# Split single-pass products in the second block's mixer projections, panels in two slots, longer expert rows

## The chip, the cores and the metric

One core of a Trainium2 chip runs the whole program. The metric is the device time of one execution in microseconds (us), as the median of the runs. Engines are named as in the profile: PE is TensorE, DVE VectorE, ACT ScalarE, POOL GpSimd, and SP (SyncE) issues nearly all transfers. A matrix product with fp32 operands leaves two MATMUL records in the trace, one with operands rounded to fp32r leaves one.

## What is computed

256 rows of 1024 fp32 values go through two blocks. The first has a hybrid attention mixer and a mixture of 32 experts, the second two layers, each with a mixer and a convolutional FFN.

```python
def moe_ffn(h, router_w, router_b, w1, b1, w2, b2):
    ...
        hb = xb @ w1[e] + b1[e]
    ...
        return ((u + 1.0) * glu) @ w2[e] + b2[e]

def even_mixer(x, w_in, w_out, rel_bias):
    h = x @ w_in
    q_r, k_r, v_r, g_r, q_d, k_d, v_d = jnp.split(h, list(EVEN_SPLITS), axis=-1)
    y_r = retention(...)
    y_r = merge_heads(head_norm(y_r)) * jax.nn.silu(g_r.astype(jnp.float32))
    y_d = merge_heads(dilated_attention(...))
    y = jnp.concatenate([y_r, y_d], axis=-1).astype(x.dtype)
    return y @ w_out

def odd_mixer(x, w_in, gate_b, conv_w, w_out):
    h = x @ w_in
    qk, v, o, gates = jnp.split(h, list(ODD_SPLITS), axis=-1)
    qk = jax.nn.silu(causal_dwconv(qk, conv_w))
    ...
    y = mlstm(...)
    y = merge_heads(y) * jax.nn.sigmoid(o.astype(jnp.float32))
    return y.astype(x.dtype) @ w_out

def second_block(x, ...):
    for layer in range(DEPTH_2):
        mix = even_mixer(...) if layer % 2 == 0 else odd_mixer(...)
        x = layer_norm(DEEPNORM_ALPHA * x + mix, ln_g[layer, 0], ln_b[layer, 0])
        ffn = conv_ffn(x, ffn_w_up[layer], ffn_conv_w[layer], ffn_conv_b[layer], ffn_w_down[layer])
        x = layer_norm(DEEPNORM_ALPHA * x + ffn, ln_g[layer, 1], ln_b[layer, 1])
    return x
```

## The kernel before

Each engine runs its own instruction stream, and semaphores tie them together. The work of the mixers is a list of numbered jobs, written out by hand: PE computes job n into a PSUM bank (`run_job`), and ACT or DVE, whichever the job names, empties it (`empty_job`). All engines walk the list in the same order, so whatever is put into one engine's `empty_job` stands there between the neighbouring jobs.

The weights of the projections come in panels of 1024 by 512 (2 MB), each in one of four slots of a ring, slot q % 4 for panel q. SP loads a panel as soon as the last job of the panel four before it has run (L850). The FFN's inputs lie in two of these slots as well (L860, L866).

The projections in the second block have four kinds of jobs. A `b_feature` or `conv` job (L1499) multiplies 128 columns of a panel, as the stationary operand, with the transposed rows: 8 products of 256 columns. A `b_token` job (L1504) and a `mix_out_b` job (L1531) multiply 128 rows, as the stationary operand, with a whole panel: 8 products of 512. All of these are fp32. There are 32, 14 and 8 jobs of these kinds.

In the odd layer 16 convs follow the row spreads (L1550). DVE empties a conv in four steps (L2211, three of L2213), ACT takes a tanh of the result (L1022), and one job later DVE makes the last product (L2100, `finish_conv`). Between them stand score jobs (L1556), the first after eight convs, the fifth after all 16.

The FFN of the second block already runs on split operands: ACT copies a weight to an fp32r tile (L1222, L1227), DVE subtracts it from the original (L2547, L2552), and PE adds three products per chunk, high by high, high by low and low by high (L1931, L1943). The first of these splits stand in ACT's stream just ahead of the output projection (`first_hi`).

An expert has eight chunks of w1 (128 by 2048, 1 MB, rows of 8 KB) and eight of w2 (0.5 MB, rows of 4 KB), one buffer each. SP loads the next expert's chunk when the present one's has been used (`load_expert`, L811, L814); the hidden products are L1746, the output's L1770. The gathered rows and the hidden values are transposed on PE, 128 columns at a time (L1723, L1764).

The bias table of the even layer's attention is built by a store of 1.5 MB to DRAM (L883) and two skewed reads of it (L890), which SP issues after the first four panels. DVE adds a mask to it (L2490).

## Time and profile before

| | us |
|---|---|
| median of 3 runs (2230.53 to 2280.92) | 2233.08 |
| profiled execution | 2232.53 |
| its span | 2230.7 |
| experts | about 441 to 1441 |
| even mixer, output projection, layer norm | 1441 to 1636 |
| FFN of the even layer | 1636 to 1822 |
| odd mixer, output projection, layer norm | 1822 to 2027 |
| FFN of the odd layer | 2027 to 2214 |

The mean granted clock of TensorE is 0.974 of its full speed. The first table of the page gives each engine's share: PE 94%, DVE 31%, ACT 20%. Those are averages over stages with different limits, so each stage has to be read by itself, with the chain of waits and a table of windows.

### The profile page before, as it was taken

To read this page: it belongs to the slowest core of one execution; us is meant where nothing else is said; L and a number is where in the kernel's file an instruction comes from. 1 tells how busy PE (TensorE), PEld (TensorE's weight loads), DVE (VectorE), ACT (ScalarE), POOL (GpSimd) and SP (SyncE) were. 2 spreads that over 40 slices of the span, in tenths; PEclk is the share of its full clock that TensorE was granted. 3 is DMA by queue.
4 is the path that set the end of the run, shared out by engine and by line. 5 is a ranking of instruction groups with operands and counts; after the bars stand their busy time and mean duration, and the time that the engine had idled before them with its cause. 6 is when DMAs were issued, how large, how long until landed. Compare 5 with 4: busy or idle time off the path is not lost.

```text
span 2230.7 us, 29842 instructions
## 1 busy us (share of the span) xinstructions
PE 2091.8 (94%) x10964; PEld 1191.7 (53%) x10965; DVE 701.3 (31%) x1479; ACT 448.3 (20%) x874; POOL 0.2 (0%) x4
## 2 busy tenths in 40 slices
PE   6999989899989999999999999899999999999997
PEld 3767757433333333322222333366489986748996
DVE  2223223311111111111111111213357753525776
ACT  1322230100000000000000000112245431114443
POOL 0000000000000000000000000000000000000000
PEclk8999989899989999999999999999999999999999
DMA  9244663489988999999999989963166545432652
GB/s 352 91 161 179 227 191 137 201 360 417 417 313 329 417 417 417 417 416 417 417 416 417 417 333 418 389 155 124 32 176 191 176 135 132 151 104 86 196 170 84
DMA packets 225886, 590.97 MB, mean 265 GB/s; under 512 B 14667, under 2 KB 114562, under 8 KB 189860
## 3 DMA queue, kind: packets, MB, share of 16 engines
q1 hardware_dynamic: 223804, 587.69, 71.1%
q10 hardware_dynamic: 2024, 2.46, 0.4%
q8 instruction: 42, 0.69, 0.1%
q14 instruction: 16, 0.13, 0.0%
HBM read 587.48 MB, written 2.62 MB: 265 GB/s over the span
## 4 chain that ended last, share of the span: by engine, by line
PE 76%; DMA 9%; SPq 7%; DVE 3%; issue 2%; ACT 2%; ACTq 0%; DVEq 0%
PE psum L1746 13%; PE psum L1931 11%; DMA lower<-in_exp_w 8%; PE psum L1397 7%; PE psum L1770 7%; PE psum L1943 5%; PE psum L1499 5%; SPq L814 5%; PE psum L1504 5%; PE psum L1531 2%; PE psum L1790 2%; PE psum L1714 2%; SPq L811 2%; PE psum L1478 2%; PE psum L1484 1%
## 5 line engine op out<-in xcount | busy, mean ns | idle before, releaser
L1746 PE MATMUL psum<-lower,upper 128*64 128x512 f32 x2176 | 492.7, 602 | 28.8 <-DMA lower<-in_exp_w 28.8
L1746 PEld LDWEIGHTS psum<-lower,upper 128*64 128x64 f32 x2176 | 147.7, 137 | 373.1 <-issue 288.4
L1931 PEld LDWEIGHTS psum<-rounded 128*128 128x128 f32 x2112 | 258.6, 189 | 3.4
L1931 PE MATMUL psum<-rounded 128*128 128x256 f32 x2112 | 260.1, 283 | 0.0
L1770 PE MATMUL psum<-upper 128*64 128x512 f32 x1088 | 240.5, 595 | 8.0 <-ACT upper L1166 8.0
L2392 DVE TENSOR_SCALAR upper<-psum 128x512 f32<-128x512 f32 x34 | 23.5, 692 | 700.3 <-PE psum L1746 698.6
L1397 PE MATMUL psum<-upper,lower 128*128 128x256 f32 (+1 forms) x880 | 167.7, 392 | 4.1 <-ACT upper L961 4.1
L1770 PEld LDWEIGHTS psum<-upper 128*64 128x64 f32 x1088 | 75.3, 137 | 152.6 <-issue 137.0
L1397 PEld LDWEIGHTS psum<-upper,lower 128*128 128x128 f32 (+1 forms) x880 | 130.2, 175 | 37.1 <-issue 12.4
L1943 PE MATMUL psum<-rounded 128*128 128x512 f32 x528 | 128.8, 392 | 2.4 <-DVE rounded L2588 2.4
L1161 ACT ACTIVATE upper<-upper 128x512 f32<-128x512 f32 x32 | 20.2, 630 | 506.1 <-DVE upper L2392 506.1
L1499 PE MATMUL psum<-upper,lower 128*128 128x256 f32 x512 | 113.8, 381 | 1.2 <-DVE upper L2189 1.1
L2547 DVE TENSOR_TENSOR rounded<-lower,rounded 128x1024 fp32r<-128x1024 f32 x88 | 107.1, 1222 | 6.1 <-ACT rounded L1222 3.5
L1943 PEld LDWEIGHTS psum<-rounded 128*128 128x128 f32 x528 | 96.0, 188 | 22.0 <-DVE rounded L2588 3.2
L1499 PEld LDWEIGHTS psum<-upper,lower 128*128 128x128 f32 x512 | 96.2, 190 | 16.2 <-ACT upper L1079 1.3
L1504 PE MATMUL psum<-lower,upper 128*128 128x512 f32 x224 | 102.1, 611 | 1.4 <-ACT upper L1079 1.4
L1222 ACT ACTIVATE rounded<-lower 128x1024 fp32r<-128x1024 f32 x88 | 91.4, 1046 | 0.0
L1504 PEld LDWEIGHTS psum<-lower,upper 128*128 128x128 f32 x224 | 43.2, 196 | 53.0 <-issue 51.3
L1790 PE MATMUL psum<-upper 64*128 64x512 f32 x280 | 69.6, 614 | 0.8 <-ACT upper L1187 0.8
L1714 PE MATMUL psum<-upper 128*64 128x512 f32 x264 | 63.8, 605 | 0.0
L1187 ACT ACTIVATE upper<-psum 128x512 f32<-128x512 f32 x32 | 19.1, 597 | 216.1 <-PE psum L1770 216.1
L1334 PE MATMUL psum<-lower 128*128 128x512 f32 x86 | 45.2, 678 | 15.9 <-DMA lower<-in_const_a 8.3
(374 smaller groups left out, 1777.4 us busy)
## 6 DMA issues: line engine op xcount, KB each, us to landing
lower<-in_exp_w SPq DMA_DIRECT2D x256, 1024.0 KB, 17.0
upper<-in_exp_w SPq DMA_DIRECT2D x256, 512.0 KB, 17.5
lower<-in_ffn_w_up SPq DMA_DIRECT2D x88, 512.0 KB, 5.3
lower<-in_mod_w SPq DMA_DIRECT2D x12, 2048.0 KB, 10.3
lower<-in_w_in SPq DMA_DIRECT2D x12, 2048.0 KB, 9.1
lower<-in_ffn_w_down SPq DMA_DIRECT2D x44, 512.0 KB, 5.7
lower<-in_odd_w_in SPq DMA_DIRECT2D x8, 2048.0 KB, 11.6
lower<-in_even_w_in SPq DMA_DIRECT2D x7, 2048.0 KB, 11.7
```

The lines of the kernel that those rows point to most:

```text
L814: sp.dma_start(w2[k], expert_row("exp_w2", e, slice(P * k, P * k + P))).then_inc(w2_in[k], 16)
L1222: act.activation(rounded(up_parts[b][0][:, at]), ring[ffn_panels[layer][b] % 4][:, at], ACT.Copy).then_inc(up_hi_ready, 1)
L1397: ins = pe.matmul(o[m * half:m * half + m, 0:T], w[:, k, start:start + m], hT[:, k, :], start=(k == 0), stop=(k == KD - 1), tile_position= ...
L1499: ins = pe.matmul(o[:, 0:T], w[:, k, jb["start"]:jb["start"] + P], xT[:, k, :], start=(k == 0), stop=(k == KD - 1))
L1504: ins = pe.matmul(o[:, :], xT[:, k, P * jb["tile"]:P * jb["tile"] + P], w[:, k, :], start=(k == 0), stop=(k == KD - 1))
L1714: ins = pe.matmul(bank[6][64 * half:64 * half + 64], select[:, i, :], h2[:, i, 512 * half:512 * half + 512], start=(i == 0), stop=(i == NT ...
L1746: ins = pe.matmul(bank[first_bank + r // 2][64 * half:64 * half + 64], rows, w1[k][:, 512 * r:512 * r + 512], start=False, stop=(k == W1_O ...
L1770: ins = pe.matmul(o[64 * half:64 * half + 64], rows[:, k % 4, 64 * (k // 4):64 * (k // 4) + 64], w2[k][:, 512 * half:512 * half + 512], st ...
L1790: ins = pe.matmul(bank[2 * i + half], matrix[rows_, P * i:P * i + P], y[rows_, :], start=False, stop=True, skip_group_check=True)
L1931: ins = pe.matmul(bank[4 + b][:, T * g:T * g + T], w[:, g, k, :], x[:, k, :], start=(k == m == 0), stop=(k == KD - 1 and m == 2))
L1943: ins = pe.matmul(bank[2 * i + half], h[:, P * i:P * i + P], w[:, 512 * half:512 * half + 512], start=False, stop=True, skip_group_check=True)
L2547: return dve.tensor_tensor(rounded(up_parts[b][1][:, at]), ring[ffn_panels[layer][b] % 4][:, at], rounded(up_parts[b][0][:, at]).bitcast(F ...
```

## The change

Three things change. First, all 54 projection jobs of the second block use three single-pass fp32r products for each fp32 one. A panel is split in four pieces of 128 by 1024: ACT writes the rounded part to one of four tiles (`split_hi`), DVE replaces the panel by the remainder (`split_lo`). 76 pieces are split; `split_at` says in which job's `empty_job` each stands, two jobs ahead of its first use (twenty for the output projection), but not before the last use of the piece four before. The transposed rows are split likewise in four quarters of 512 columns. Second, panels have only two slots, since the other two hold the split tiles; the FFN's inputs move to the areas of the bias table and of the scores, and wait for the attention to end. The order of several steps changes with it: the mask is added to the bias table after the first token jobs, retention's norm comes ahead of the gate tokens, the output projection goes by halves, and `first_hi` stands two jobs later. Third, an expert's chunks are loaded in pairs, with two rows of the weight in a partition's row (16 KB of w1, 8 KB of w2), 4 and 4 transfers instead of 8 and 8; the transposes take every second column.

```diff
+        def of_chunk(v, k):
+
+            at = 2 * P * (k // 2)
+            return v[:, at:at + 2 * P].rearrange("q (p s) -> q s p", s=2)[:, k % 2, :]
...
+        for m, pc in enumerate(pieces):
+            if m in (0, 1, first_odd_piece, first_odd_piece + 1):
+                continue
+            ahead = 20 if jobs[pc["first"]]["kind"] == "mix_out_b" else 2
+            at = pc["first"] - ahead
+            if m >= 4:
+                at = max(at, pieces[m - 4]["last"] + (pieces[m - 4]["used"] is None))
+            if m in (first_odd_piece + 2, first_odd_piece + 3):
+                at = job_og
+            split_at.setdefault(max(at, n_jobs + 4), []).append(m)
...
-            def expert_row(name, e, rows_):
+            def expert_rows(name, e, j):
                 which = slice(e, e + 1) if isinstance(e, int) else bass.ds(e, 1)
-                return a[name][0, which, rows_, :].rearrange("o p n -> (o p) n")
-
-            def load_expert(e, wait_chunk, wait_output):
+                return a[name][0, which, 2 * P * j:2 * P * j + 2 * P, :].rearrange("o (p s) n -> (o p) (s n)", s=2)
+
+            def load_expert(e, wait_pair, wait_output):
...
                 for n, k in enumerate(W1_ORDER):
-                    wait_chunk(n)
+                    if n % 2:
+                        continue
+                    wait_pair(n + 1)
...
-                if q - n_panels < 4:
-
-                    sp.wait_ge(w1_used, N_EXP * KD)
...
+                if held_before[q] is None:
+
+                    sp.wait_ge(w1_used, (N_EXP - 1) * KD + 2 if panel_slot[q] == 1 else N_EXP * KD)
                 else:
-                    sp.wait_ge(job_done, last_job[q - 4] + 1)
...
+                    sp.wait_ge(job_done, last_job[held_before[q]] + 1)
...
-            for q in range(n_panels, n_panels + 4):
+            for q in range(n_panels, n_panels + 2):
                 load_panel(q)
 
             sp.wait_ge(bias_row_ready, 1)
...
+            def split_hi(m):
+
+                pc = pieces[m]
+                act.wait_ge(slot_in[panel_slot[pc["panel"]]], panel_full[pc["panel"]])
+                if m >= 4:
+                    wait_piece_free(act, m - 4)
+                w, hi = piece_views(m)
+                act.activation(rounded(hi), w, ACT.Copy).then_inc(w_hi_ready, 1)
...
             def empty_job(n):
                 jb = jobs[n]
+                if n >= n_jobs:
+                    for m in split_at.get(n, ()):
+                        split_hi(m)
...
-            for n in range(even_end, even_mix_end):
-                if n == job_mix0:
-
-                    act.wait_ge(job_done, job_mix0)
...
+            for n in range(job_mix0, even_mix_end):
+                if n == job_mix0 + 2:
                     first_hi(0)
                 empty_job(n)
...
                     for k in range(KD):
-                        ins = pe.matmul(o[:, 0:T], w[:, k, jb["start"]:jb["start"] + P], xT[:, k, :],
-                                        start=(k == 0), stop=(k == KD - 1))
+                        if m == 0 and k % 2 == 0:
+                            pe.wait_ge(x_lo_ready, k // 2 + 1)
+                        for t, (w, x) in enumerate(((hi, x_h), (hi, x_l), (lo, x_h))):
+                            ins = pe.matmul(o[:, 0:T], w[:, k, :], x[:, k, :],
+                                            start=(k == t == 0), stop=(k == KD - 1 and t == 2))
...
-                    ins = pe.transpose(bank[7][:, P * j:P * j + P], xg[:, P * j:P * j + P], ident)
+                    ins = pe.transpose(bank[7][:, P * j:P * j + P], of_chunk(xg, j), ident)
...
+            def split_lo(m):
+
+                dve.wait_ge(w_hi_ready, m + 1)
+                w, hi = piece_views(m)
+                dve.tensor_tensor(rounded(w), w, rounded(hi).bitcast(F32), ALU.subtract).then_inc(w_lo_ready, 1)
...
             def empty_job(n):
                 jb = jobs[n]
+                if n >= n_jobs:
+                    for m in split_at.get(n, ()):
+                        split_lo(m)
+                if n == job_gr - 1:
+                    normalize_retention()
```

ACT's row of steps at the start of the conv stage before: L1017 are the last exponentials after the row spreads, L1018 a small one, L1022 the tanh of a conv, and L1079 empties another job's bank.

```order
L1017 ACTIVATE upper<-upper 128x128
L1017 ACTIVATE upper<-upper 128x256
L1018 ACTIVATE upper<-upper 128x8
L1022 ACTIVATE upper<-upper 128x256 x11
L1079 ACTIVATE upper<-psum 128x128
L1022 ACTIVATE upper<-upper 128x256 x2
```

The same place now, where L1081 is `split_hi`, L1114 and L1115 the exponentials and L1119 the tanh.

```order
L1114 ACTIVATE upper<-upper 128x128
L1114 ACTIVATE upper<-upper 128x256
L1115 ACTIVATE upper<-upper 128x8
L1081 ACTIVATE rounded_ring<-ring 128x1024
L1119 ACTIVATE upper<-upper 128x256
L1081 ACTIVATE rounded_ring<-ring 128x1024
L1119 ACTIVATE upper<-upper 128x256
```

Between two tanh steps there is now one copy of a piece of a panel, and one stands ahead of the first.

DVE's row of steps there before: the four steps that empty a conv (L2211, L2213), then the last product of the conv before (L2100).

```order
L2211 TENSOR_SCALAR upper<-psum,lower 128x256
L2213 SCALAR_TENSOR_TENSOR upper<-psum,lower,upper 128x255
L2213 SCALAR_TENSOR_TENSOR upper<-psum,lower,upper 128x254
L2213 SCALAR_TENSOR_TENSOR upper<-psum,lower,upper 128x253
L2100 SCALAR_TENSOR_TENSOR upper<-upper 128x256
L2211 TENSOR_SCALAR upper<-psum,lower 128x256
```

The same place now, where L2267 is `split_lo`, L2389 and L2391 are the four steps and L2240 the last product.

```order
L2267 TENSOR_TENSOR rounded_ring<-ring,rounded_ring 128x8x128
L2389 TENSOR_SCALAR upper<-psum,lower 128x256
L2391 SCALAR_TENSOR_TENSOR upper<-psum,lower,upper 128x255
L2391 SCALAR_TENSOR_TENSOR upper<-psum,lower,upper 128x254
L2391 SCALAR_TENSOR_TENSOR upper<-psum,lower,upper 128x253
L2240 SCALAR_TENSOR_TENSOR upper<-upper 128x256
L2267 TENSOR_TENSOR rounded_ring<-ring,rounded_ring 128x8x128
L2389 TENSOR_SCALAR upper<-psum,lower 128x256
```

The subtraction for a later conv now stands ahead of the four steps of each conv.

ACT's row of steps at the even layer's output projection before: the four turned quarters (L1079, 256 wide), the first five splits of the FFN (L1222, L1227), and then the four output jobs (L1079, 512 wide) and the layer norm's roots (L1271).

```order
L1079 ACTIVATE upper<-psum 128x256 x4
L1222 ACTIVATE rounded<-lower 128x1024 x4
L1227 ACTIVATE rounded<-lower 128x1024
L1079 ACTIVATE upper<-psum 128x512 x4
L1271 ACTIVATE upper<-upper 128x1 x2
```

The same place now, where L1176 empties the output jobs, L1081 splits pieces of the second panel, L1319 and L1324 are the FFN's first five splits, and L1378 is the roots.

```order
L1176 ACTIVATE upper<-psum 128x512
L1081 ACTIVATE rounded_ring<-ring 128x1024 x3
L1176 ACTIVATE upper<-psum 128x512
L1319 ACTIVATE rounded<-upper 128x1024 x4
L1324 ACTIVATE rounded<-upper 128x1024
L1081 ACTIVATE rounded_ring<-ring 128x1024
L1176 ACTIVATE upper<-psum 128x512 x2
L1378 ACT_TABLE_LOAD
L1378 ACTIVATE upper<-upper 128x1 x2
```

The last piece of the second panel has come to stand behind the five splits of the FFN, and a table load ahead of the roots.

## Rows read from the trace of the kernel before

**Rows 1.** The page: the chain that ended last, share of the span by engine.

```profile
PE 76%; DMA 9%; SPq 7%; DVE 3%; issue 2%; ACT 2%; ACTq 0%; DVEq 0%
```

**Rows 2.** That chain in the experts: start us, us, what.

```profile
686.76 13.89 PE psum L1746 x64
...
714.01 13.89 PE psum L1746 x64
...
868.84 24.62 DMA lower<-in_exp_w
...
1232.23 24.80 DMA lower<-in_exp_w
```

**Rows 3.** Windows: us, PE, PEld, DVE, ACT, POOL busy, granted clock, DMA share, GB/s.

```profile
320.00:330.00 10.00, 6.95 (x38) 4.18 (x38) 0.58 (x2) 5.44 (x24) 0.00 (x0) 0.67 1.03 303
...
686.00:850.00 164.00, 162.50 (x824) 55.85 (x816) 27.55 (x63) 14.53 (x24) 0.00 (x0) 1.00 0.99 406
850.00:1264.00 414.00, 381.98 (x1868) 122.73 (x1864) 61.74 (x136) 33.10 (x55) 0.00 (x0) 1.00 1.02 417
...
1874.00:1905.00 31.00, 27.87 (x130) 24.24 (x129) 21.30 (x48) 6.20 (x17) 0.00 (x0) 1.00 0.60 148
```

**Rows 4.** The chain that ended last in the second block.

```profile
1488.18 13.80 PE psum L1504 x32
...
1584.24 1.28 ACT L1259
1586.09 2.15 DVE upper L2521 x8
...
1647.13 2.78 PE psum L1943 x12
1649.90 5.75 PE psum L1931 x48
...
1874.01 27.84 PE psum L1499 x128
```

**Rows 5.** Timeline of PE, first and fifth score job: start, us, [idle before].

```profile
1904.97 0.68 PE L1556 MATMUL psum<-upper 128*128 128x128 f32 x4 [3.13 <-DVE upper L2100]
...
1939.46 0.68 PE L1556 MATMUL psum<-upper 128*128 128x128 f32 x4 [2.27 <-DVE upper L2100]
```

**Rows 6.** Groups by line, 1440 to 2231 us, and transposes of 440 to 1440.

```profile
L2547 DVE TENSOR_TENSOR rounded<-lower,rounded 128x1024 fp32r<-128x1024 f32 x88 | 107.1, 1222 | 6.1 <-ACT rounded L1222 3.5
L1222 ACT ACTIVATE rounded<-lower 128x1024 fp32r<-128x1024 f32 x88 | 91.4, 1046 | 0.0
L2490 DVE TENSOR_TENSOR upper<-upper 128x3072 f32<-128x3072 f32 x1 | 3.4, 3359 | 28.3 <-DMA upper<-bias_rows 28.3
...
L1764 PEld LDWEIGHTS psum<-lower,upper 128*128 128x128 f32 x136 | 14.3, 141 | 4.7 <-DVE upper L2400 4.2
```

**Rows 7.** Timelines of ACT and DVE in the conv stage.

```profile
1880.14 0.40 ACT L1022 ACTIVATE upper<-upper 128x256 f32<-128x256 f32 x1
...
1884.61 0.48 DVE L2211 TENSOR_SCALAR upper<-psum,lower 128x256 f32<-128x256 f32 x1 [1.08 <-PE psum L1499]
1885.13 1.52 DVE L2213 SCALAR_TENSOR_TENSOR upper<-psum,lower,upper 128x255 f32<-128x255 f32 x3
1886.56 0.42 DVE L2100 SCALAR_TENSOR_TENSOR upper<-upper 128x256 f32<-128x256 f32 x1
```

**Rows 8.** Timeline of SP's queue at the bias table; landing of the panels (L850).

```profile
1437.45 5.55 SPq L883 DMA_DIRECT2D bias_rows<-upper  x1
1481.17 1.01 SPq L890 DMA_DIRECT2D upper<-bias_rows  x2
...
DMA to landing us min/median/max: 7.6/10.7/19.6
```

**Rows 9.** Transfers from 876 to 891 us (w1) and from 894 to 902 (w2).

```profile
DMA packets 866, 6.31 MB, mean 421 GB/s; under 512 B 96, under 2 KB 96, under 8 KB 96
...
DMA packets 901, 3.28 MB, mean 410 GB/s; under 512 B 101, under 2 KB 101, under 8 KB 901
```

More of the change, by code:

```diff
@@ L629, in program @@
-            panel_full.append(slot_total[q % 4])
+            slot_total[panel_slot[q]] += {"branch": 16 if pl[1:] == (1,) else 32}.get(pl[0], 16)
+            panel_full.append(slot_total[panel_slot[q]])
+        pieces, pieces_of = [], {}
+        piece_total = 0
+        for n, jb in enumerate(jobs):
+            if n < n_jobs or jb["kind"] not in ("b_feature", "conv", "b_token", "mix_out_b"):
+                continue
+            q = jb["panels"][0]
+            if jb["kind"] in ("b_feature", "conv"):
+                pieces_of[n] = [len(pieces)]
+                pieces.append(dict(panel=q, part=jb["start"] // P, rows=False, first=n, last=n, used=None))
+            elif jb["tile"] == 0:
+                pieces_of[n] = list(range(len(pieces), len(pieces) + 4))
+                for m in jb.get("chunks", range(4)):
+                    pieces.append(dict(panel=q, part=m, rows=True, first=n, used=None))
+            else:
+                pieces_of[n] = next(pieces_of[m] for m in range(n - 1, 0, -1) if q in jobs[m]["panels"])
+                for m, piece in enumerate(pieces_of[n]):
+                    pieces[piece]["last"] = n
+                    if m < 3:
+                        piece_total += 1
+                        pieces[piece]["used"] = piece_total
@@ new lines, in program @@
+        first_odd_piece = next(m for m, pc in enumerate(pieces) if pc["panel"] > gp)
+        split_at = {}
+        for m, pc in enumerate(pieces):
[8 more added lines that the diff above has]
+            split_at.setdefault(max(at, n_jobs + 4), []).append(m)
```

311 lines of the change are left out of this document (203 added, 108 removed).

## The prediction

> **What bounds the kernel now.** I read the chain that ended last first: three quarters of the span is TensorE (PE), and after it come the loads of expert weights [rows 1]. Then I read that chain stretch by stretch, since the two halves of the change fall on stretches with different limits.
>
> The experts run in two modes. Until about 868 us each takes 27.25 us, the distance of two L1746 pieces, and PE waits for nothing; from 868.84 to 1232.23 twelve take 363.4 us, 30.3 each, and the chain passes through the load of weights [rows 2]. The 16 DMA engines show a share of 0.99 to 1.02 and up to 417 GB/s from 686 on [rows 3]: the transfers run without a pause from there to 1257 (1232.23 + 24.80), some 18.8 experts, and what a transfer saves anywhere in it is saved at its end, since PE until 868 only used up the lead of the loads.
>
> In the second block PE sets the pace nearly everywhere. A feature or conv job (16 records of L1499) takes 27.84/8 = 3.48 us, a token job (16 records of L1504) 6.90 us, a job of the output projection, of the same products, about as much [rows 4]. ScalarE (ACT) and VectorE (DVE) are much idler, but in the conv stage DVE is already busy 21.3 of 31 us [rows 3], and PE waits for it twice, 3.13 us before the first and 2.27 us before the fifth score job [rows 5].
>
> **Part 1, the products.** The FFN has the same three-product form: 48 products of 256 columns in 5.75 us, 0.120 us each, and 12 of 512 in 2.78 us, 0.231 us each [rows 4]. A feature or conv job becomes 24 products: 2.88 us, 0.60 less. A token or output job becomes 24 of 512: 5.54 us, 1.36 less. 32 × 0.60 + 14 × 1.36 + 8 × 1.36 = 49 us less on PE. That is what PE gives back if nothing new makes it wait.
>
> **Part 2, the price on ACT and DVE.** 76 quarter panels are split, each by a copy on ACT and a subtraction on DVE; the FFN's same steps take 1.05 and 1.22 us on average [rows 6]. That is 80 us of ACT and 93 us of DVE, in some 340 us of the two mixers, where both were idle most of the time. By busy time it fits; by order it need not, since a split stands on each engine's queue between steps that wait for one another. So I followed the order, job by job, with these durations; where I say below how late a piece comes, it is an estimate from that.
>
> *Conv stage.* On ACT the copy for conv n+3 stands behind the tanh of conv n, which waits for DVE's four steps on conv n; on DVE the subtraction for conv n+3 stands ahead of the four steps of conv n+1 and waits for that copy. So one lap is a closed chain, whatever PE does: four steps, 1884.61 to 1886.65, 2.04; tanh 0.3 to 0.4; copy 1.05; subtraction 1.22, less 0.09 by which DVE's next step starts before the last has ended (1886.56 against 1886.65); two hand-overs of 0.04 [rows 6, 7]. Sum 4.6 us a conv, against 3.48 before and 2.88 of products. The start is late too: the exponentials (they end at 1880.1, where the first tanh starts, 6.1 us after the row spreads end at 1874.0 [rows 4, 7]) stand ahead of the copy that releases the first four steps: 6.1 + 1.0 + 1.2 + 2.04 = 10.4 us to the end of the first four steps, then 15 laps, 69; for the score steps between I take half of what 1904.97 to 1939.46 [rows 5] holds above eight convs (34.5 − 27.8 = 6.7, bounds 0 and 6.7), 3.4; then the four pieces of the next token panel, split between the last tanh and the last product of DVE: 4 × 1.2 + 1.0 = 5.9, and 0.5 for that step. 89 to 93 us from the row spreads to the fifth score job; before it was 65.5. I take +26, bounds +14 (half of the pieces find a gap) and +28.
>
> *Rest of the odd layer.* Four value tokens −5.4, their first pieces being split behind the FFN. Four o tokens −5.4, with one piece late by 1.4 and another wait of about 1: −3. Output: four jobs −5.4, but the last quarter of the second panel is copied on ACT behind the five first FFN copies (4 × 1.0 + 1.04 = 5.0, then 1.04 + 1.2 for itself = 7.2, against 4.2 of products that PE has meanwhile): +3, so −2.4. Two slots cost nothing here: one comes free four laps, 18 us, before the next panel's first split, and a panel lands in 7.6 to 19.6 us [rows 8]; without that cover each of four panels would add up to 10. Odd layer: +26 − 5.4 − 3 − 2.4 = **+15**, bounds +3 and +22.
>
> *Even layer.* Features of q, k and the first tokens: 8 × 0.60 + 2 × 1.36 = −7.5. Ahead of the first product a quarter of the rows must be copied and subtracted, half of a piece each, about +1. The third panel may now be loaded only when the first is used up (about 1472), and on SyncE (SP) it stands behind the bias store and its two reads. The store landed at 1481.2 with four panels ahead of it [rows 8]; with two ahead, 4 MB or 10 us less at 417 GB/s, at 1471; a panel takes 7.6 to 19.6 us to land; PE needs it at 1484: 0 to +7, I take +1. In the middle (first scores to the second v_r token), the DVE step on the bias table, 3.36 us [rows 6], hidden beside the features until now, comes into the row ahead of the first maximum; and of the pieces five stand behind exponentials or sums of the attention and come 0.7 to 3.4 us late, about 5 together: 8 × 0.60 + 2 × 1.36 = −7.5 + 3.4 + 5 = +1. At the end: two g tokens and four output jobs −8.1; the norm of retention is moved ahead of the g tokens, which takes the table load and eight steps off the chain, 1.28 + 2.15 = −3.4 [rows 4], but three subtractions now stand there on DVE, +3.7; g pieces behind exponentials +2.2; last output quarter behind the FFN copies +3; the layer norm's root now pays a table load, 1.28: −1.3. The FFN's first inputs, which SP now issues only when the attention has ended (about 1584), have the whole output projection to land in: nothing. Even layer: −7.5 + 1 + 1 + 1 − 1.3 = **−6**, bounds −14 and +3.
>
> **Part 3, longer expert rows.** In 15 us of w1 alone 770 long packets of 8 KB went by, in 8 us of w2 alone 800 of 4 KB [rows 9]: 16 × 15 / 770 = 0.312 us of an engine and 16 × 8 / 800 = 0.160. Two of 4 KB would be 0.320, so 8 ns of each packet are fixed. Per expert 64 fewer packets an engine (32 of w1, 32 of w2): 0.5 us of 30.3; × 18.8 = −10. Against that a pair of chunks is awaited and released together, later by one chunk (13.89 / 8 = 1.74 us of products) at the start and at the end of the stretch: +3.5. I take **−7**, bounds −10 (the later release is hidden) and +3.5 (rows still go out in 8 KB packets).
>
> The Trainium skill, page DMA: Bandwidth & Descriptors, section Where 436 GB/s comes from, puts the ports' ceiling at 435 GB/s. An estimate from it: 12.6 MB in 28.9 us, so at the very best 1.4 us an expert, −26 in all; the 417 GB/s of the trace is already 96% of that.
>
> The transposes now read every second column as the stationary operand. No row shows such a load. Eight loads an expert of 141 ns [rows 6] lie between: nothing, or double, 1.1 us in each of the 13 experts that PE paces, +15. Less than nothing is excluded, since as many columns are loaded. I take 0: all of it is fp32, as before.
>
> **The sum.** The profiled execution took 2232.5 us (its span and 1.8 around it), 0.6 under the median of the three runs. 2232.5 − 7 − 6 + 15 = 2234.5; I say **2234**, that is, no change. Its own range is 2218 to 2250.
>
> **Rivals.**
> 1. *PE keeps the pace.* The splits find gaps and ACT and DVE never end last: 2232.5 − 49 − 7 = 2176. For it: both engines are under half busy; against it: the closed lap of the conv stage, which needs no busy engine. One layer hidden and not the other gives 2195 to 2218.
> 2. *The longer rows cost.* Strided loads at double price and no gain of bandwidth: 2234 + 10 + 15 = 2259.
> 3. *TensorE's clock falls where it now waits.* In the conv stage PE would work 2.88 of 4.6 us. In 320 to 330 us, busy 6.95 of 10, the granted clock was 0.67; where it was busy 382 of 414 us between waits for weights (850 to 1264) it was 1.00 [rows 3]; nothing here shows 62% in short gaps. At 1.2 GHz a conv takes 5.75 us, more than the lap: 16 × 1.1 = +18; in the even middle eight features and two tokens grow by 8 × 2.88 + 2 × 5.54 = 34, of which some 8 are waits now: +26. 2234 + 44 = **2278**, slower than before by 2%. It decides from a mean granted clock of 2.88/4.6 = 0.62 in the conv stage.
> 4. *The change doesn't do what it says:* long rows go out in short packets, 2234 + 10 = 2244; within the forecast's range.
>
> The Trainium skill, page TensorE: Matmul & The Clock Gate, section Loop structure matters more than you think, speaks against this change: a loop nest that waits between its products loses the clock, one that keeps them dense doesn't. By that rule rival 3 holds; the row at 320 agrees with it, the experts' row doesn't yet.
>
> **How the numbers follow.** Forecast 0.55 (rival 4 in it). Between it and rival 1, 0.13. Rival 1, 0.11. Rival 2, 0.10. Rival 3, 0.11, of which about 0.03 for one stage alone, near 2255. A measurement of this kernel can tell some 2% (45 us) from no change: faster 0.11, slower 0.09 (rival 3 whole, and its neighbourhood), same 0.80. From 2195 to 2270 some 0.2 is left out: rival 1 below, rival 3 above.
>
> **What would show it.** Conv stage: starts of the tanh steps 4.6 us apart (3.45 to 3.6 if rival 1 holds), the chain there on ACT and DVE, PE busy about two thirds, clock 1.00. L1499's and L1504's successors at 0.12 and 0.23 us a product. Experts in the DMA stretch 29.6 to 29.8 us each, 420 to 427 GB/s, packets of 16 KB. Transposes' weight loads at 141 ns. Even mixer 6 us shorter, odd mixer 15 longer. The prediction fails if the lap is shorter than 4.2 us (a step that I took as ordered isn't), or if the clock in either mixer leaves 1.00.

## The result, and the profile after

The changed kernel takes 2244.59 us (median of 6 runs, 2241.01 to 2250.29), the kernel before 2233.77 beside it (6 runs). Two of these six, 2280.92 and 3102.31 us, lie far above the rest and are left out of the ratio. The ratio is 1.006, with a 95% interval of 1.0046 to 1.0073: 0.6% slower. Against the limit of 2% this is no change. The forecast was 2234, range 2195 to 2270.

The profiled execution took 2245.19 us, its span is 2243.4, against 2232.53 and 2230.7 before. Cut at events that both kernels have, read from the timelines of PE:

| stretch | before, us | after, us | difference | predicted |
|---|---|---|---|---|
| start to the first feature product | 1460.3 | 1455.8 | −4.5 | −6 |
| features to the first FFN | 175.3 | 170.8 | −4.5 | −7 |
| first FFN to the end of the row spreads | 238.4 | 231.6 | −6.8 | −5.4 |
| row spreads to the fifth score job | 65.5 | 98.9 | +33.4 | +26 |
| fifth score job to the second FFN | 87.7 | 82.8 | −4.9 | −5.4 |
| second FFN to the end | 203.6 | 203.5 | 0 | 0 |

The +1 that the prediction put ahead of the first feature product stands in the first row here. A stretch before an FFN ends with the last residual product ahead of it. One stretch of 99 us costs more than all the others give back. First the experts, in the windows view of after:

```profile
686.00:850.00 164.00, 162.58 (x818) 57.22 (x816) 27.52 (x63) 14.04 (x24) 0.00 (x0) 1.00 0.98 410
850.00:1264.00 414.00, 385.50 (x1906) 131.02 (x1904) 62.82 (x139) 33.91 (x56) 0.00 (x0) 1.00 1.01 426
```

Against [rows 3] the engines are as full (share 1.01) and carry 426 instead of 417 GB/s. From 879.64 to 1235.79 twelve experts start, 29.68 us each; before it was 30.30, from 877.42 to 1240.98. The stretch of experts as a whole is 6.6 us shorter; the first block, which the change doesn't touch, is 1.5 us longer in this execution. That is scatter: in the profiles of the changed kernel and its variants below the first expert's products start between 437.6 and 442.7 us. The split of the rows ahead of the first feature product adds the remaining 0.6.

The groups of after, with busy time, mean ns, and the idle time before with what ended it:

```profile
L2267 DVE TENSOR_TENSOR rounded_ring<-ring,rounded_ring 128x1024 fp32r<-128x1024 f32 x76 | 91.3, 1223 | 87.5 <-ACT rounded_ring L1081 86.1
L1081 ACT ACTIVATE rounded_ring<-ring 128x1024 fp32r<-128x1024 f32 x76 | 77.7, 1049 | 30.9 <-PE psum L1509 15.8
L1904 PEld LDWEIGHTS psum<-lower,upper 128*128 128x128 f32 x136 | 18.8, 207 | 4.7 <-DVE upper L2578 4.2
```

The splits cost what the FFN's cost [rows 6], and DVE sat idle 87.5 us ahead of its subtractions, 86.1 of them until a copy of ACT. That ACT waits for DVE in turn shows in the conv stage. The last row is the transposes' weight load over every second column: 207 ns, 141 before.

Now the conv stage. ACT's timeline in after: L1119 is the tanh of a conv, L1081 the copy of a piece. The convs are counted from 1.

```profile
1872.18 0.42 ACT L1119 ACTIVATE upper<-upper 128x256 f32<-128x256 f32 x1 [3.23 <-DVE upper L2391]
1872.51 1.04 ACT L1081 ACTIVATE rounded_ring<-ring 128x1024 fp32r<-128x1024 f32 x1
1876.79 0.42 ACT L1119 ACTIVATE upper<-upper 128x256 f32<-128x256 f32 x1 [3.24 <-DVE upper L2391]
...
1881.39 0.42 ACT L1119 ACTIVATE upper<-upper 128x256 f32<-128x256 f32 x1 [3.23 <-DVE upper L2391]
...
1902.28 0.42 ACT L1119 ACTIVATE upper<-upper 128x256 f32<-128x256 f32 x1 [3.24 <-DVE upper L2391]
...
1913.86 0.42 ACT L1119 ACTIVATE upper<-upper 128x256 f32<-128x256 f32 x1 [10.22 <-DVE upper L2391]
...
1936.88 0.42 ACT L1119 ACTIVATE upper<-upper 128x256 f32<-128x256 f32 x1 [2.69 <-DVE upper L2391]
1937.21 1.99 ACT L1081 ACTIVATE rounded_ring<-ring 128x1024 fp32r<-128x1024 f32 x2
1947.22 0.42 ACT L1119 ACTIVATE upper<-upper 128x256 f32<-128x256 f32 x1 [8.02 <-DVE upper L2391]
```

The first starts are 4.61 and 4.60 us apart: the closed lap. But 1902.28 to 1913.86 is 11.6, and 1936.88 to 1947.22 is 10.3. What PE did there, in its timeline (L1643 conv products, L1696 score jobs):

```profile
1884.16 3.10 PE L1643 MATMUL psum<-rounded_ring 128*128 128x256 f32 x24 [1.49 <-DVE rounded_ring L2267]
...
1905.39 1.19 PE L1696 MATMUL psum<-upper 128*128 128x128 f32 x4 [8.91 <-DVE upper L2240]
1906.23 8.35 PE L1643 MATMUL psum<-rounded_ring 128*128 128x256 f32 x48
...
1921.92 4.56 PE L1643 MATMUL psum<-rounded_ring 128*128 128x256 f32 x24 [2.07 <-DVE rounded_ring L2267]
...
1939.65 5.46 PE L1643 MATMUL psum<-rounded_ring 128*128 128x256 f32 x24 [3.58 <-DVE rounded_ring L2267]
...
1957.03 1.19 PE L1696 MATMUL psum<-upper 128*128 128x128 f32 x4 [7.75 <-DVE upper L2240]
```

PE waits 8.91 us for the last product of conv 8, and only behind that score job come the convs 9 and 10, though their subtractions had ended at 1900.2 and 1904.8: PE takes the jobs in the order of the list, so the chain drains and fills again. The two convs then take 8.35 us where two of the even layer's features take 5.94. The windows say why; the first line is of the kernel before, the others are of after:

```profile
1872.00:1940.00 68.00, 62.60 (x296) 54.30 (x296) 45.82 (x115) 10.13 (x28) 0.00 (x0) 1.00 0.49 135
...
1856.00:1905.00 49.00, 29.60 (x202) 27.64 (x200) 34.38 (x63) 17.18 (x28) 0.00 (x0) 0.89 0.49 126
1905.00:1958.00 53.00, 36.37 (x223) 34.65 (x223) 34.41 (x73) 13.41 (x21) 0.00 (x0) 0.79 0.32 82
1875.00:1895.00 20.00, 13.99 (x110) 13.30 (x110) 15.07 (x28) 5.46 (x8) 0.00 (x0) 1.00 0.40 106
1905.00:1915.00 10.00, 9.61 (x55) 9.59 (x56) 2.95 (x10) 1.14 (x2) 0.00 (x0) 0.67 0.06 19
```

With gaps of 1.5 us in each 4.6 the granted clock was 1.00 from 1875 to 1895, that is 2.4 GHz; behind the wait of 8.91 us it was 0.67 over ten microseconds, a mixture of 1.2 and 2.4 GHz. Over the two halves of the stage it was 0.89 and 0.79, against 1.00 in the kernel before.

The start of the stage, in the chain that ended last:

```profile
1844.45 13.76 DMA ring<-in_odd_w_in
...
1858.23 1.06 ACT rounded_ring L1081
```

The panel of the first convs was issued when the job ahead had used up its slot, at 1844.45, and landed at 1858.21, when PE was done with the row spreads (1858.15). The copy of its first piece came then. DVE's timeline there:

```profile
1859.32 1.23 DVE L2267 TENSOR_TENSOR rounded_ring<-ring,rounded_ring 128x1024 fp32r<-128x1024 f32 x1 [1.27 <-ACT rounded_ring L1081]
...
1860.99 1.21 DVE L2267 TENSOR_TENSOR rounded_ring<-ring,rounded_ring 128x1024 fp32r<-128x1024 f32 x1
```

The first two subtractions stand between the steps that empty the row spreads, ahead of the maxima that the exponentials wait for. So the exponentials are late by DVE's 1.27 us of waiting for that copy and by some 2.3 us of the two subtractions themselves.

### The profile page after: what moved, and what is told of

The parts are those of the page before. It is cut to its first block and busy times, and to the rows that moved or that the text cites. A ratio compares the mean times of both kernels' runs of the same rounds, so it can differ in the third digit from the quotient of the medians.

```text
span 2243.4 us, 29843 instructions
## 1 busy us (share of the span) xinstructions
PE 2057.5 (92%) x11396; PEld 1245.0 (55%) x11397; DVE 798.9 (36%) x1572; ACT 533.2 (24%) x968; POOL 0.2 (0%) x4
## 5 line engine op out<-in xcount | busy, mean ns | idle before, releaser
L1886 PE MATMUL psum<-ring,upper 128*64 128x512 f32 x2176 | 486.2, 601 | 25.6 <-DMA ring<-in_exp_w 25.6
L1886 PEld LDWEIGHTS psum<-ring,upper 128*64 128x64 f32 x2176 | 152.2, 138 | 358.9 <-issue 304.9
L1536 PE MATMUL psum<-upper,ring 128*128 128x256 f32 (+1 forms) x880 | 166.2, 388 | 4.5 <-ACT upper L1031 4.5
L1536 PEld LDWEIGHTS psum<-upper,ring 128*128 128x128 f32 (+1 forms) x880 | 129.3, 173 | 37.3 <-issue 12.0
L1509 PE MATMUL psum<-rounded_ring 128*128 128x512 f32 x528 | 134.1, 412 | 12.2 <-DVE rounded_ring L2267 7.1
L1643 PE MATMUL psum<-rounded_ring 128*128 128x256 f32 x768 | 108.1, 305 | 27.0 <-DVE rounded_ring L2267 25.1
L1509 PEld LDWEIGHTS psum<-rounded_ring 128*128 128x128 f32 x528 | 103.5, 199 | 36.0 <-DVE rounded_ring L2267 6.5
L2267 DVE TENSOR_TENSOR rounded_ring<-ring,rounded_ring 128x1024 fp32r<-128x1024 f32 x76 | 91.3, 1223 | 87.5 <-ACT rounded_ring L1081 86.1
L1643 PEld LDWEIGHTS psum<-rounded_ring 128*128 128x128 f32 x768 | 104.2, 212 | 31.5 <-issue 29.8
L2715 DVE TENSOR_TENSOR rounded<-upper,rounded 128x1024 fp32r<-128x1024 f32 x88 | 107.0, 1222 | 2.6
L1319 ACT ACTIVATE rounded<-upper 128x1024 fp32r<-128x1024 f32 x88 | 91.4, 1045 | 0.0
L1081 ACT ACTIVATE rounded_ring<-ring 128x1024 fp32r<-128x1024 f32 x76 | 77.7, 1049 | 30.9 <-PE psum L1509 15.8
## 6 DMA issues: line engine op xcount, KB each, us to landing
ring<-in_mod_w SPq DMA_DIRECT2D x12, 2048.0 KB, 10.3
```

The costliest lines, as they stand in the source:

```text
L1081: act.activation(rounded(hi), w, ACT.Copy).then_inc(w_hi_ready, 1)
L1319: act.activation(rounded(up_parts[b][0][:, at]), ffn_in[b][:, at], ACT.Copy).then_inc(up_hi_ready, 1)
L1509: ins = pe.matmul(o[:, :], x[:, k, at], w[:, kk, :], start=first, stop=last or not fresh, skip_group_check=not fresh)
L1536: ins = pe.matmul(o[m * half:m * half + m, 0:T], w[:, k, start:start + m], hT[:, k, :], start=(k == 0), stop=(k == KD - 1), tile_position= ...
L1643: ins = pe.matmul(o[:, 0:T], w[:, k, :], x[:, k, :], start=(k == t == 0), stop=(k == KD - 1 and t == 2))
L1886: ins = pe.matmul(bank[first_bank + r // 2][64 * half:64 * half + 64], rows, w1[k][:, 512 * r:512 * r + 512], start=False, stop=(k == W1_O ...
```

## The experiments

**Whose order?** Here the pieces of a conv are split three jobs ahead of it instead of two.

```diff
-ahead = 20 if jobs[pc["first"]]["kind"] == "mix_out_b" else 2
+ahead = {"mix_out_b": 20, "conv": 3}.get(jobs[pc["first"]]["kind"], 2)
```

> Convs' pieces are split three jobs ahead of their first use instead of two; nothing else changes. If the order of the steps closes the lap (tanh of conv n, then copy, then subtraction, then the four steps of conv n+1), splitting further ahead changes nothing: laps stay 4.6 us and the time stays within 3 us of the changed kernel's 2244. If pieces merely come too late, the laps fall towards 3.6 us and the time to about 2228.

Measured: 2243.25 us (10 runs), ratio 1.0047, interval 1.0033 to 1.006. The first tanh steps start at 1871.99, 1876.60, 1881.20, 1885.80: still 4.60. An earlier split moves no lap of the first half; from row spreads to fifth score it is 94.2 us instead of 98.9, the gain lying in the second half, where the score jobs stand between.

**Taking the subtraction out of the lap.** On DVE, a piece's subtraction stands behind the conv's own four steps instead of ahead of them.

```diff
-                if n >= n_jobs:
+                behind = jb["kind"] == "conv" or len(unfinished) > 0
+                if n >= n_jobs and not behind:
                     for m in split_at.get(n, ()):
                         split_lo(m)
...
+                if n >= n_jobs and behind and jb["kind"] != "conv":
+                    for m in split_at.get(n, ()):
+                        split_lo(m)
...
                     unfinished.append(n)
+                    for m in split_at.get(n, ()):
+                        split_lo(m)
```

> In the conv stage VectorE's subtraction stands behind the conv's own steps instead of ahead of them; as much work on every engine. If the order closes the lap, a lap is now VectorE's own work, 2.04 + 0.42 + 1.14 = 3.6 us, the fifth score job comes some 18 us earlier, and the time is about 2226 (2218 to 2232). If it is the amount of split work that costs, nothing changes: 2244.

Measured: 2245.54 us (4 runs), ratio 1.0062, interval 1.0037 to 1.0086. A miss by 19.5 us, and the most useful run. PE's timeline of this kernel:

```profile
1879.48 3.10 PE L1643 MATMUL psum<-rounded_ring 128*128 128x256 f32 x24 [0.32 <-DVE rounded_ring L2267]
1882.90 3.10 PE L1643 MATMUL psum<-rounded_ring 128*128 128x256 f32 x24 [0.32 <-DVE rounded_ring L2267]
...
1893.43 1.19 PE L1696 MATMUL psum<-upper 128*128 128x128 f32 x4 [4.02 <-DVE upper L2240]
...
1914.16 5.35 PE L1643 MATMUL psum<-rounded_ring 128*128 128x256 f32 x24 [3.66 <-DVE rounded_ring L2267]
...
1922.86 4.53 PE L1643 MATMUL psum<-rounded_ring 128*128 128x256 f32 x24 [2.91 <-DVE rounded_ring L2267]
```

In the first half the lap is 3.42 us (1879.48 to 1882.90; 3.6 expected), as the theory of the closed lap wants. In the second half it is 7.9 to 8.7 (8.70 from 1914.16 to 1922.86), and first to fifth score takes 61.0 us instead of 51.6. Two *jobs* ahead is two convs ahead only where the jobs are convs; with a score job between, it is one conv, and then the subtraction for the next conv waits for the steps of this one: another closed chain, through PE.

**Two convs ahead.** The same kernel, but pieces of a conv are placed two convs ahead, whatever stands between.

```diff
+            if jobs[pc["first"]]["kind"] == "conv" and jobs[pc["first"]]["order"] >= 2:
+                at = next(k for k, other in enumerate(jobs)
+                          if other["kind"] == "conv" and other["order"] == jobs[pc["first"]]["order"] - 2)
```

> As with the subtraction behind the conv's steps, but each conv's piece is split two convs ahead instead of two jobs ahead (in the second half of the convs two jobs ahead is only one conv). Theory: there, split and conv wait for one another, which ate the gain of the first half. Then all laps are 3.4 us and the fifth score job stands about 80 us after the row spreads instead of 98.9: 2227 (2222 to 2233). If the second half is slow for PE's lower clock alone, its laps stay near 8 us and the time at 2243.

Measured: 2218.55 us (4 runs), ratio 0.9934, interval 0.9909 to 0.996, better than expected. Row spreads to fifth score 73.5 us. PE's timeline here:

```profile
1879.66 3.11 PE L1646 MATMUL psum<-rounded_ring 128*128 128x256 f32 x24 [0.30 <-DVE rounded_ring L2270]
1883.08 3.11 PE L1646 MATMUL psum<-rounded_ring 128*128 128x256 f32 x24 [0.31 <-DVE rounded_ring L2270]
...
1914.39 3.11 PE L1646 MATMUL psum<-rounded_ring 128*128 128x256 f32 x24
...
1929.62 0.95 PE L1699 MATMUL psum<-upper 128*128 128x128 f32 x4 [2.84 <-DVE upper L2243]
```

This order, with no operation added or removed, is worth 26 us by the medians against the changed kernel, and 25.3 of the stage's loss of 33.4 us: most of that loss was the order's. The subtraction behind the conv's steps alone gave nothing; the greater distance without it was tried only as three jobs, for 1.3 us by the medians.

**The conv stage in fp32.** The 16 convs use fp32 products on the panels, as before; the other jobs stay split. This undoes one part of the change.

```diff
-            if n < n_jobs or jb["kind"] not in ("b_feature", "conv", "b_token", "mix_out_b"):
+            if n < n_jobs or jb["kind"] not in ("b_feature", "b_token", "mix_out_b"):
...
-                elif kind in ("b_feature", "conv"):
+                elif kind == "conv":
+                    w = ring[panel_slot[jb["panels"][0]]].rearrange("p (k n) -> p k n", k=KD)
+                    for k in range(KD):
+                        ins = pe.matmul(o[:, 0:T], w[:, k, jb["start"]:jb["start"] + P], xT[:, k, :],
+                                        start=(k == 0), stop=(k == KD - 1))
+                elif kind == "b_feature":
```

> The 16 convs of the odd layer are fp32 products from the panel again, with no pieces of theirs split; everything else as in the changed kernel, two slots too. If the closed lap is what the odd layer lost, the stage from the row spreads to the fifth score job falls from 98.9 to about 66 to 70 us and the time to about 2213 (2208 to 2219), faster than the kernel before. If panels in two slots are what costs, they still do: above 2230.

Measured: 2221.47 us (5 runs), ratio 0.9943, interval 0.9923 to 0.9964. The gain on the changed kernel is 23 us, 8 less than expected. The first and the fifth score job, and the two convs behind the first, in PE's timeline:

```profile
1890.20 0.68 PE L1701 MATMUL psum<-upper 128*128 128x128 f32 x4 [3.13 <-DVE upper L2245]
1890.72 8.76 PE L1638 MATMUL psum<-upper,ring 128*128 128x256 f32 x32
...
1931.87 1.19 PE L1701 MATMUL psum<-upper 128*128 128x128 f32 x4 [7.76 <-DVE upper L2245]
```

The first wait is back at the 3.13 of [rows 5]; the second is not, 7.76 against 2.27: four pieces of the next token panel still stand on DVE ahead of the last product. The stage takes 75.0 us against 65.5 before. For the first panel of the convs PE waits 0.74 us here. Behind the first score job, after the same wait, two convs take 8.76 us; in the kernel before they take 7.07.

**Longer rows alone.** The kernel before, with nothing of the change but the expert rows of 16 and 8 KB and the strided transposes that go with them.

```diff
-            def expert_row(name, e, rows_):
+            def expert_rows(name, e, j):
...
-                    ins = pe.transpose(o[:, P * j:P * j + P], hidden[:, P * j:P * j + P], ident)
+                    ins = pe.transpose(o[:, P * j:P * j + P], of_chunk(hidden, j), ident)
```

> The kernel before with the longer expert rows alone (pairs of chunks, transposes of every second column). If the two parts of the change don't touch one another, it gains what the experts' stretch gained in the changed kernel, 6.6 us: 2227 (2225 to 2230), 29.7 us an expert in the stretch that transfers pace, 27.3 where PE paces. If the gain came only with the panels' new slots, 2233.

Measured: 2227.02 us (10 runs), ratio 0.9972, interval 0.996 to 0.9984. That is 6.6 us less by the medians of its own comparison, as predicted. Its window and its transposes' loads:

```profile
850.00:1264.00 414.00, 385.65 (x1907) 131.29 (x1903) 62.84 (x139) 33.91 (x56) 0.00 (x0) 1.00 1.01 426
...
L1773 PEld LDWEIGHTS psum<-lower,upper 128*128 128x128 f32 x136 | 18.8, 207 | 4.7 <-DVE upper L2409 4.2
```

So bandwidth and the slower load both belong to the rows.

**The FFN's copies a job later.** The five first FFN copies on ACT stand a job later, so that the last quarter of the second output panel is split in time.

```diff
-                if n == job_mix0 + 2:
+                if n == job_mix0 + 3:
                     first_hi(0)
...
-                if n == job_mix1 + 2:
+                if n == job_mix1 + 3:
                     first_hi(1)
```

> In both layers ScalarE's five first copies of the FFN stand one job later, behind the last piece of the second output panel. If that piece is late because it stands behind them, PE's wait of 2.6 us in the output projection goes in both layers, 5 us in all: 2239 (2237 to 2241). If something else is late there (the panel, the slot of the piece), nothing changes: 2244.

Measured: 2242.99 us (8 runs), ratio 1.0043, interval 1.0027 to 1.0058. PE's timeline at the end of the even mixer, first of the changed kernel, then of this one (L1509 output, L1634 transposes, L1721 residual):

```profile
1603.10 1.88 PE L1509 MATMUL psum<-rounded_ring 128*128 128x512 f32 x6 [2.64 <-DVE rounded_ring L2267]
...
1618.81 1.09 PE L1634 MATMUL psum<-lower,upper 128*128 128x128 f32 x8 [1.79 <-DVE upper L2708]
1620.57 1.09 PE L1634 MATMUL psum<-lower,upper 128*128 128x128 f32 x8 [0.68 <-ACT upper L1168]
1622.76 3.84 PE L1721 MATMUL psum<-upper 128*128 128x128 f32 x32 [1.09 <-DVE upper L2369]
```

```profile
1603.81 5.70 PE L1509 MATMUL psum<-rounded_ring 128*128 128x512 f32 x24
...
1616.34 1.97 PE L1634 MATMUL psum<-lower,upper 128*128 128x128 f32 x8 [2.54 <-DVE upper L2708]
1618.57 1.97 PE L1634 MATMUL psum<-lower,upper 128*128 128x128 f32 x8 [0.26 <-ACT upper L1168]
1621.63 6.00 PE L1721 MATMUL psum<-upper 128*128 128x128 f32 x32 [1.09 <-DVE upper L2369]
```

The wait of 2.64 us is gone, as predicted of its cause, and the time is 4 us above what was expected. The norm behind it now makes PE wait 2.54 instead of 1.79, and the same transposes and residual products take 1.97 and 6.00 instead of 1.09 and 3.84. From 1616 to 1627 the granted clock was 1.00 in the changed kernel, from 1616 to 1628 it is 0.57 here: what was saved in waiting was paid back in clock. The even layer is 170.4 us long instead of 170.8.

**Filling the two long waits.** Filler products (14 and 12 of 512 columns, results unused) run ahead of the first and the fifth score job.

```diff
+                if kind == "ml_scores" and jb["u"] in (0, 4):
+                    keep_busy(bank[0], 14 if jb["u"] == 0 else 12)
```

> Before the first and the fifth score job of the odd layer PE does 14 and 12 products into a bank that nobody reads, inside waits of 8.9 and 7.8 us; their results are not used. If the lower clock behind these waits is a cost, the two convs behind the first take 6.0 us instead of 8.35 and the token job behind the second 5.6 instead of 7.7: about 4 us less, 2240. If the order of ACT and DVE hides it, the granted clock is 1.00 there and the time still 2244.

Measured: 2243.19 us (8 runs), ratio 1.0047, interval 1.0032 to 1.0061. The two convs behind the first score take 5.99 us instead of 8.35, so the clock was the cause of their length. The total hardly moves: the fillers themselves run to 1906.7 and 1957.97, 2.9 and 2.4 us past the point at which the score jobs could have started (DVE's last products end at 1903.64 and 1955.44). So the run shows what the clock costs behind the first wait, 2.4 us, and not what the stage would take without it.

**The parts that helped, together.** Convs in fp32, the last product of a conv ahead of pieces on DVE, the bias table's step among the features again, the g tokens' pieces spread over the jobs ahead, the FFN's copies later.

```diff
+                if jb["kind"] != "conv":
+                    finish_conv()
                 if n >= n_jobs:
                     for m in split_at.get(n, ()):
                         split_lo(m)
...
-                if jb["kind"] != "conv":
-                    finish_conv()
...
+            if pc["first"] == job_gr - 1:
+                at = pc["first"] - 8 + 2 * pc["part"]
```

> The changed kernel with fp32 convs, the FFN's first copies one job later, the last product of a conv ahead of the four pieces of the next token panel, the mask on the bias table already beside the features, and the gate tokens' four pieces split two jobs apart. If the costs add up as the traces say (3.4 for the mask, about 3 for the gate pieces, 5 for the FFN copies, 5 for the last product), 2221 - 16 = 2205 (2200 to 2213), faster than both kernels.

Measured: 2210.59 us (4 runs), ratio 0.9893, interval 0.9866 to 0.992: faster than both kernels by 1 to 1.5%, which is beyond the interval and under the limit of 2%. The conv stage takes 65.4 us, as before the change: the wait ahead of the fifth score job went from 7.76 to 2.27 with the order of the last product on DVE. The stage is 9.6 us shorter than with fp32 convs alone; by the medians the whole is 10.9 shorter.

**The same without fp32 convs.** Two convs ahead as above, with the bias step and the spread g pieces of the combined kernel, all products in three passes.

```diff
+            if pc["first"] == job_gr - 1:
+                at = pc["first"] - 8 + 2 * pc["part"]
...
             for n in range(n_jobs + 4, first_even):
                 empty_job(n)
+                if n == n_jobs + 8:
+                    dve.wait_ge(bias_in_b, 32)
+                    dve.wait_ge(consts_b_in, 32)
+                    chained(dve.tensor_tensor(toep, toep, cbc("log_mult").rearrange("p (o n) -> p o n", o=1)
+                                              .to_broadcast([P, 8, 384]), ALU.add))
```

> The changed kernel with the conv pieces' subtraction behind the conv's own steps and two convs ahead, and in the even layer the bias table's step beside the features again and the four pieces of the g tokens spread over the eight jobs ahead of them. The products stay in three passes. Order theory: the odd stage stays at 73 to 75 us from the row spreads' end to the fifth score job, and the even layer gives back the 2 us by which the g tokens' wait shrank in the combined run and some of the 3.4 of the bias table: 2214 us, 2211 to 2217. Rival, each layer's clock sets the time and the even layer gives nothing, since its products there run at a lower clock behind other waits: 2218 to 2220, as with two convs ahead alone.

Measured: 2221.59 us (10 runs), ratio 0.9948, interval 0.9934 to 0.9962. The rival came nearer: the even layer, 170.77 us from features to FFN, is as long as in the changed kernel to the hundredth. Its rows at the norm:

```profile
1617.98 1.96 PE L1639 MATMUL psum<-lower,upper 128*128 128x128 f32 x8 [0.68 <-ACT upper L1173]
1621.03 5.65 PE L1726 MATMUL psum<-upper 128*128 128x128 f32 x32 [1.09 <-DVE upper L2378]
```

The waits there are those of the changed kernel (0.68 and 1.09), and yet the products ran at the lower clock (0.69 from 1616 to 1627, where it was 1.00 in the changed kernel): 0.87 + 1.81 = 2.7 us more, the same as was saved ahead.

**Giving the clock back.** The combined kernel with seven filler products ahead of the transposes of each norm behind a mixer, instead of five; beside it the combined kernel again on the same chip.

```diff
-                        keep_busy(bank[3 if n == odd_mix_end else 7], 5 if n > n_jobs else 7)
+                        keep_busy(bank[3 if n == odd_mix_end else 7], 5 if n == even_all_end else 7)
```

> The combined kernel with seven filler products instead of five ahead of the transposes of each layer norm behind a mixer: they fill 1.8 of the 2.54 us for which TensorE waits there, and touch nothing else. Clock theory (the microseconds saved ahead of the norm were given back as slower transposes and residual products behind the wait): in the even layer the second eight transposes go from 1.97 back to 1.09 us and the 32 residual products from 6.69 to 3.84, about 3.5 us, in the odd layer about 1: 2206 us. Rival, the clock of those products doesn't hang on this wait: rows and time as in the combined kernel, 2210 to 2211.

> The combined kernel again, on the same chip as the one with more filler products, for their comparison: 2210.6 us, 2207 to 2214.

Measured: 2208.13 us (4 runs, 2205.74 to 2209.28) with more fillers, ratio to the kernel before 0.9896, interval 0.9879 to 0.9913; 2211.65 (4 runs, 2209.36 to 2213.1) without, ratio 0.991, interval 0.9893 to 0.9928. PE's timeline, with more fillers and then without:

```profile
1609.77 1.09 PE L1636 MATMUL psum<-lower,upper 128*128 128x128 f32 x8 [0.68 <-ACT upper L1170]
1611.95 3.84 PE L1728 MATMUL psum<-upper 128*128 128x128 f32 x32 [1.09 <-DVE upper L2376]
```

```profile
1612.26 1.97 PE L1636 MATMUL psum<-lower,upper 128*128 128x128 f32 x8 [0.34 <-ACT upper L1170]
1615.32 6.70 PE L1728 MATMUL psum<-upper 128*128 128x128 f32 x32 [1.09 <-DVE upper L2376]
```

The rows changed as the clock theory said (granted clock 1.00 in the first, 0.57 in the second), the even layer is 3.8 us shorter, and the medians differ by 3.5 us (4.5 expected). This is the fastest version of the study.

## Why the prediction held, and where it was off

**The whole.** No change was right, and for the reason given: PE's saving is eaten where the splits close a chain with steps that wait for one another. The undone order (26 us) and the undone convs (23 us) show that the loss sits there. Of the predicted sum of +2 the execution made +12.7, and 7.4 of the 10.7 between them lie in one term. By one of its own signs the prediction failed all the same: it was to fail if the clock in either mixer left 1.00. The clock was 0.84 in the conv stage and 0.96 in the even mixer, where the kernel before has 1.00, and its price stood in no term of the sum.

**The mis-sized term** is the odd layer's conv stage, +33.4 where I took +26 (bounds 14 and 28). The terms that I wrote down give 89.2 us for it, 2.3 less than the +26 stands for; measured are 98.9, that is 9.7 more than the terms. The lap of 4.6 us was right (4.60 and 4.61), and so were the tail from the last tanh to the fifth score job (6.5 us, 6.4 in the sum) and the split's prices. Two assumptions of the term failed.
- "15 laps, 69; for the score steps 3.4." From the first to the sixteenth tanh (1872.18 to 1950.53) it is 78.4 us, 6.0 more than 72.4. I had called the lap independent of PE, and it is, until a score job stands between convs on PE: then convs 9 and 10 wait on PE's queue for conv 8's last product, the chain drains and must fill again, 11.6 us in place of 4.6, and once more 10.3 us ahead of conv 15, whose pieces are copied only behind the tanh of conv 14. Three intervals of 2.5 to 3.4 us give a little back. The lower clock is part of it: the fillers took 2.4 us off the two convs behind the first score. How much it costs in the whole stage isn't shown.
- "Two slots cost nothing here." From the row spreads to the end of the first four steps it was 14.0 us instead of 10.4, +3.6. The first panel of the convs landed as late as the row spreads ended, and that is the 1.3 us for which DVE waited. The other 2.3 are no matter of slots: the first two subtractions stand on DVE ahead of the maxima, a step of the order that I had left out. I had set the landing (7.6 to 19.6 us) against four laps of convs, but the slot of this panel comes free in a token job, 13.7 us ahead of the need.

**Experts.** −7 predicted, −6.6 measured, 29.68 us each and 426 to 427 GB/s: right in sign, size and place, and the same in the kernel before with nothing else changed. One step was wrong without effect. I expected the transposes' strided loads at 141 ns; they take 207. Yet an expert in the stretch that PE paces takes 27.32 us against 27.25: +0.07, where eight loads of 66 ns more would be 0.53 and a doubled load 1.1. So most of it doesn't show in the pace. The change's transfers are long ones, too: from 850 to 1264 us 16240 packets moved 176 MB, before it 31765 moved 172 MB, which rules out rival 4.

**Even layer.** −6 predicted, −3.9 measured, with the 0.6 ahead of its first product. Features and tokens gave 7.4. In the middle +1 was taken and 0 came. The end came out at +2.8 instead of −1.3: on ACT the g tokens' four pieces are copied one behind the other ahead of the step that empties a bank for PE, and PE waited 5.15 us for that step, 3.8 more than before, where I had put 2.2. The two g tokens behind that wait took 13.21 us, at a granted clock of 0.83, where two tokens at 1.00 take 11.07. The piece behind the FFN's copies cost the 2.64 that I had put at 3. That none of this pays once repaired (bias step, g pieces, FFN copies) I hadn't thought of: the norm's products lose at the lower clock what is saved ahead of them, unless the longer wait is filled.

**The rivals.** PE keeping the pace (2176) is out: even with two convs ahead the stage takes 73.5 us, 8 more than in the kernel before. Longer rows as a cost (2259) is out by the kernel with rows alone. The falling clock (2278) was to decide from a mean clock of 0.62 in the stage. That was a slip: 2.88/4.6 is PE's busy share of a lap, and the rival's 1.2 GHz would show as 0.50. Measured were 0.84 over the stage, 1.00 in the laps from 1875 to 1895 and 0.67 behind the long wait, so the rival holds for places, not for the stage. The Trainium skill, page TensorE: Matmul & The Clock Gate, section Loop structure matters more than you think, warns that a long wait ahead of every product lets TensorE go cold; the trace agrees for the single waits of 8.91 and 3.58 us. The gaps of 1.5 us in each lap, which left the clock at 1.00, are no such case.

**What stays open.** Why equal waits at the norm (0.68 and 1.09) go with 3.84 us of residual products in one kernel and 5.65 in another isn't settled. The same is so at the first score job: behind an equal wait of 3.13 us two convs took 7.07 us in the kernel before and in both runs of the combined one, 8.00 with longer rows alone, and 8.76 with fp32 convs and with more fillers. I only know that in the combined kernel a shorter wait ahead of the norm's products mended them (0.82 instead of 2.54 us). How the stage would do with a third slot wasn't tried, nor two convs ahead without the moved subtraction.

## What to carry to other kernels

When operands are split on side engines, count each split as a step of those engines' queues and close every loop that it makes; the lap of such a loop, not the engines' busy share, is the new pace. Place the splits by a distance in consumers of the same chain, not in jobs, and put them behind the steps that release the next consumer: here the two together were 26 us, and the second alone nothing. A loop that you take as independent of an engine that works through a fixed list restarts whenever that engine waits for its last result, and a wait saved ahead of a short run of products may come back as a lower clock in it, so read both rows before you book the gain.

## What the runs showed of the hardware

- A weight load of 128 columns at every second column in fp32 took 207 ns, against 141 side by side, in the changed kernel and in the one with the longer rows alone.
- Rows of 16 KB for w1 and 8 KB for w2 moved 426 GB/s at a DMA share of 1.01, against 417 with half the length.
- The granted clock stayed at 1.00 through gaps of 1.5 us in laps of 4.6 (1875 to 1895). Behind single waits of 8.91, 3.66 and 3.58 us it was 0.67 (over 10 us), 0.53 and 0.50 (over 5.5 us each); a conv took 5.35 and 5.46 us there against 3.10. The length of one wait doesn't decide it: a conv behind 2.07 us took 4.56 us at 0.63, and behind 3.13 us the clock stayed at 1.00 in the kernel before (1904.9 to 1912).
